# Reordering gate groups, branches and score pairs within a mixer slot of an eight-core decoder trunk

### What does this kernel compute?

```python
for l in range(DEPTH):
    h = rms_norm(x, norm1[l])
    z = h @ w_in[l]
    x_pool, q, k, v, u_s, v_s, gates = jnp.split(z, splits, axis=-1)
    y_a = pool_mixer(x_pool, w_pool[l], pool_scale[l]) @ w_proj_a[l]
    q = apply_rope(rms_norm(q.reshape(B, S, N_Q_HEADS, HEAD_DIM), q_norm[l]), cos, sin)
    k = apply_rope(rms_norm(k.reshape(B, S, N_KV_HEADS, HEAD_DIM), k_norm[l]), cos, sin)
    y_b = swa_attention(q, k, v, sinks[l]) @ w_proj_b[l]        # window 128, blocks of 128
    y_c = spatial_gating(u_s, v_s, w_s[l], b_s[l], sgu_v_norm[l]) @ w_proj_c[l]
    g = jax.nn.sigmoid(gates).reshape(B, S, N_BRANCHES, D_MODEL)
    merged = g[:, :, 0] * y_a + g[:, :, 1] * y_b + g[:, :, 2] * y_c
    x = x + merged @ w_out[l]
    h = rms_norm(x, norm2[l])
    up = causal_dwconv(h @ w_up[l], conv_w[l], conv_b[l])
    gate, val = jnp.split(up, 2, axis=-1)
    x = x + (jax.nn.silu(gate) * val) @ w_down[l]
```

### What does the change do?

Within each slot of a mixer tile TensorE's order changes. Before, each branch follows its own gate group, and the two score pairs of a block lie on either side of the last gate group. After, gate groups 1 and 2 are each issued one branch earlier, and both score pairs lie between branch 1 and branch 2. The programs of the other engines, the banks and the semaphores are as they were.

```diff
@@ -560,15 +560,14 @@
                 gate(l, tau, c, 0)
                 if c - 1 in start:
                     tr(l, start[c - 1])
+                gate(l, tau, c, 1)
                 branch(l, tau, c, 0)
-                gate(l, tau, c, 1)
                 if c - 2 in start:
                     pv(l, start[c - 2])
+                gate(l, tau, c, 2)
                 branch(l, tau, c, 1)
                 if c - 1 in start:
                     qk(l, start[c - 1], 0)
-                gate(l, tau, c, 2)
-                if c - 1 in start:
                     qk(l, start[c - 1], 1)
                 branch(l, tau, c, 2)
                 if c - 3 in start:
```

### Where does the old version spend its time?

The page is one execution under the profiler, slowest core; times in us unless marked ns, Lnnn a source line. Parts: engine busy times, 40 slices in busy tenths (PEclk is TensorE's granted clock), DMA queues, the critical chain, the costliest instruction groups (busy, mean ns, idle before and its releaser), DMA issues.

```text
span 2361.9 us, 38280 instructions; the slowest of 8 cores (2349.5 to 2361.9 us)
## 1 busy us (share of the span) xinstructions
PE 1997.5 (85%) x11861; PEld 1092.2 (46%) x11861; DVE 1405.8 (60%) x2665; ACT 1002.7 (42%) x1844; POOL 168.8 (7%) x150
## 2 busy tenths in 40 slices
PE   1577787888889999999965777878888899999999
PEld 0245444444545445454532444444444455555555
DVE  2545555545549595775924455556554595685955
ACT  2444444443336263453613344444342363463633
POOL 2100000000120000000011000000010200000000
PEclk9679998989999999999986789999999999999999
DMA  9902021101559503021691020101115692113021
GB/s 170 161 9 73 1 81 28 54 28 55 122 99 192 128 1 92 28 65 47 124 182 47 10 64 27 55 28 55 47 34 136 119 188 87 37 51 86 1 58 47
DMA packets 111107, 172.16 MB, mean 73 GB/s; under 512 B 11328, under 2 KB 82240, under 8 KB 110912
## 3 DMA queue, kind: packets, MB, share of 16 engines
q0 software_dynamic: 31280, 63.41, 16.8%
q1 hardware_dynamic: 79632, 106.30, 15.2%
HBM read 198.44 MB, written 34.64 MB: 99 GB/s over the span
## 4 chain that ended last, share of the span: by engine, by line
PE 66%; DVE 13%; issue 9%; ACT 8%; DMA 3%; SPq 1%; DVEq 0%; ACTq 0%
PE ps L511 24%; PE ps L523 11%; PE ps L468 9%; PE ps L369 8%; PE ps L498 5%; PE ps L486 3%; PE ps L351 2%; PE ps L391 2%; DVE acc L967 2%; DVE hF L842 1%; ACT L636 1%; DVE th L935 1%; DVE sqr L870 1%; ACT ex L660 1%; DMA x<-xf 1%
## 5 line engine op out<-in xcount | busy, mean ns | idle before, releaser
L511 PE MATMUL ps<-hF,Wup 128*128 128x438 bf16 (+3 forms) x3520 | 647.5, 342 | 0.0
L967 DVE SCALAR_TENSOR_TENSOR acc<-ps,vecs_s,acc 128x436 f32<-128x436 f32 (+3 forms) x880 | 531.6, 655 | 44.6 <-ACT acc L706 41.7
L706 ACT ACTIVATE acc<-ps,vecs_s 128x436 f32<-128x436 f32 (+3 forms) x440 | 309.0, 704 | 488.6 <-PE ps L511 483.5
L511 PEld LDWEIGHTS ps<-hF,Wup 128*128 128x128 bf16 x3520 | 341.0, 97 | 292.8
L468 PE MATMUL ps<-hM,Wgp 128*128 128x384 bf16 (+2 forms) x2304 | 421.3, 330 | 8.1 <-ACT th L696 8.0
L523 PE MATMUL ps<-gT,Wdn 128*128 128x436 bf16 (+3 forms) x1760 | 328.3, 348 | 29.3 <-DVE xf L985 29.3
L468 PEld LDWEIGHTS ps<-hM,Wgp 128*128 128x128 bf16 x2304 | 226.1, 103 | 165.0 <-issue 46.8
L523 PEld LDWEIGHTS ps<-gT,Wdn 128*128 128x128 bf16 x1760 | 172.6, 99 | 183.4 <-issue 44.8
L696 ACT ACTIVATE th<-ps 128x384 f32<-128x384 f32 (+2 forms) x288 | 131.8, 465 | 290.6 <-PE ps L468 259.2
L935 DVE SCALAR_TENSOR_TENSOR th<-th,ps 128x384 f32<-128x384 f32 (+2 forms) x288 | 149.2, 519 | 175.4 <-PE ps L486 99.9
L369 PE MATMUL ps<-Wtm,hM 128*128 128x512 bf16 (+1 forms) x888 | 190.3, 379 | 8.8 <-DVE qkg L859 8.6
(11 more groups left out here) (121 smaller groups left out, 1680.6 us busy)
## 6 DMA issues: line engine op xcount, KB each, us to landing
Wup<-wup POOLq DMA_DIRECT2D x44, 512.0 KB, 20.1
Wgp<-wgp POOLq DMA_DIRECT2D x16, 1024.0 KB, 30.9
x<-xr SPq DMA_DIRECT2D x80, 192.0 KB, 1.9
Wdn<-wdn POOLq DMA_DIRECT2D x16, 704.0 KB, 73.3
xr<-xw SPq DMA_DIRECT2D x48, 192.0 KB, 4.6
xr<-x SPq DMA_DIRECT2D x48, 192.0 KB, 3.8
xf<-x SPq DMA_DIRECT2D x32, 218.0 KB, 3.4
x<-xf SPq DMA_DIRECT2D x32, 218.0 KB, 2.5
```

What stands on the lines that cost most here:

```text
L511: i = t.matmul(ps[:, b, 0:w], lhsT=m.Wup[j][:, gv, kc, :], rhs=m.hF[:, kc, 0:w], start=(kc == 0), stop=(kc == 7))
L706: a.activation(out=m.acc[:, v % 3, gv, 0:w], in_=ps[:, (2 * v + gv) % 5, 2:2 + w], func=AF.Identity, scale=m.vecs[:, l, 62 + ch * 3 + 2:62 ...
L967: v.scalar_tensor_tensor(out=acc, in0=ps[:, (2 * q + gv) % 5, k:k + w], scalar=m.vecs[:, l, 62 + ch * 3 + k:62 + ch * 3 + k + 1], in1=acc, ...
```

### How fast was the old version?

| | |
|---|---|
| median of 3 runs | 2363.83 us (2362.48 to 2469.35) |
| profiled execution | 2362.99 us; span of its slowest core 2361.9 us |
| TensorE matmul busy | 1997.5 us, 85% |
| VectorE busy | 1405.8 us, 60% |
| ScalarE busy | 1002.7 us, 42% |
| GpSimd busy | 168.8 us, 7% |
| granted TensorE clock, mean of the core | 0.936 |
| chain that ended last | TensorE 66%, VectorE 13%, issue 9%, ScalarE 8%, DMA 3% |

### What was predicted before the run?

TensorE was taken to set the pace in mixer slots that carry a block of the next tile. The terms summed to 2364 + 42 + 25 = 2431 us; the forecast was 2428 us, range 2400 to 2462.

### Faster or slower?

The edit cost 2.7% of the run time.

| | before | after |
|---|---|---|
| median | 2363.15 us (4 runs) | 2425.61 us (2423.94 to 2426.01, 4 runs) |
| ratio | | 1.0267, 95% interval 1.0247 to 1.0288 |
| TensorE matmul busy, slowest core | 1997.5 us | 2025.7 us |
| mean granted TensorE clock, core 2 | 0.936 | 0.922 |
| the same, median of the 8 cores | 0.940 | 0.924 |

The change made the kernel slower by 62 us. In some executions, of either kernel, the cores of one die show a lower clock and take longer; every ratio here leaves those out, so it can differ from the ratio of two plain medians. Both kernels issue the same 38280 instructions; core 2's trace after the change lacks 34 of them, all matmuls. Lines behind the diff are lower by one after the change.

A forecast was written before the change was run, and what follows sets the result against it.

The forecast's parts named there:

- The wait, forecast at 30 x 1.4 = 42 us: Between a block's two score pairs: TensorE's wait for the first exp grows from 0.77 to about 2.2 us in some 30 slots.
- The clock, forecast at some 25 us as the least sure term: Behind the new 2.2 us gaps: half-clock drops slow matmuls about 1.3 us each in two thirds of 30 slots.
- The 1.3 us: Cost of one clock drop behind a gap, from a gate group's 2.77 us instead of 1.47 after a 4 us wait.
- The two thirds: Share of the 30 slots with score pairs in which the new gap should bring a clock drop of about 1.3 us.
- The wait of the transposes for the normed q and k stays: Ahead of each transpose TensorE does the same set of groups as before, so this wait of 94.6 us stays.
- VectorE would lose under 1 us at the end of a tile: At a tile's end two branches come together, costing VectorE under 1 us each, mostly hidden.
- earlier gates help nobody: Gate groups issued earlier in the mixer slots gain nothing, since almost nothing waits for a tanh.
- The strongest way to the other side: New gaps bring no lower clock and later waits take back part: about 2400 us; chance of within 2% 0.21.

### Why was the prediction right?

**The main cause.** With both score pairs of a block back to back, the second pair waits for the first exp with nothing to do. The second pair needs a PSUM bank that the first exp frees, and that exp comes behind a table load of 1.28 us which ScalarE starts only once scores are there, 0.13 to 0.14 us after the end of the pair in the slots read. Before, a gate group of 1.47 us ran in that time and 0.76 us were idle; after, 2.17 us are. Close to that idle time TensorE's granted clock fell from 1.00 to 0.50 in 22 to 27 of the 30 slots, against 3 or 4 before, and this makes up about a third of the loss: 20 of 62 us, an estimate from the kernel with the filled gap. Putting the pairs together in the kernel before, with nothing else moved, gave 2432.7 us (ratio 1.029), the whole loss of the change (1.027). With a gate group put back between the pairs, and all else as changed, the kernel took 2345.9 us.

**The wait, forecast at 30 x 1.4 = 42 us.** The forecast was 1.4 us more idle time in each of 30 slots. Measured 40.0 us: TensorE's wait for the exp went from 33.2 to 73.2 us. The sum worked because it took the interval from pair to pair (2.55 to 2.65 us), which the change left as it was, and took away what would still run inside it. Five of the 35 waits lie at the start of a layer, ahead of the first mixer tile, where the pairs were already back to back; they stayed out of it rightly.

**The clock, forecast at some 25 us as the least sure term.** The forecast was a drop to half clock in two thirds of the 30 slots, at 1.3 us each. The 1.3 us are what the gate group of the earlier trace rows took longer (2.77 against 1.47 us), and the trace of the kernel before has the granted clock at 0.50 there (core 2, columns as for the stages):

```profile
367.40:371.40 4.00, 4.00 (x13) 1.67 (x11) 0.79 (x2) 1.02 (x3) 0.00 (x0) 0.50 0.02 4
```

The two thirds were the author's estimate, with no count behind them. For the transposes the same trace gives one (core 2): of their 20 waits of 4.07 to 5.60 us, 19 had a stretch at half clock begin within the wait or in the 2.5 us behind it, and of 17 of at most 1.22 us none had. For the gaps of 2.2 us the runs give it: in 19 to 24 more of the 30 slots than before, depending on the core, a stretch at half clock began within 2.5 us of the second pair's start. Behind a wait of 2.17 us the 24 projection matmuls of the next slot took 6.17 us instead of 4.49, at a granted clock of 0.50 against 1.00 in 2 us of them; in the mixers the granted clock (a mean over stretches at 1.00 and at 0.50) fell from 0.94 to 0.91 and from 0.92 to 0.88. A core's stretches at half clock went from 48 to 68.5 in the median of the cores, the forecast 20 more, and on the four cores with complete traces TensorE was busy 29 to 38 us longer, 1.4 to 1.7 us for each added stretch. Not all of that reaches the time, which rose by 62 us with 40 of them idle. One thing in the forecast was too narrow: it tied the drops to the small matmuls of the block outputs behind the gap, but in slot 1 of a tile no block outputs follow and the clock fell to 0.50 all the same.

That the idle time causes it is shown by filling the gap: eight matmuls more in each, whose result is thrown away, left the second pair's start where it was, brought the median clock of the cores from 0.924 back to 0.936 (0.940 before the change), and the ratio fell from 1.027 to 1.018, some 20 us. What remained above the kernel before, 1.8% or 43 us, is close to the 40 us of the wait, though some of the added drops remained too (a median of 57 stretches at half clock on a core, against 48 before). Loading the exp table early gives the same account from the other side: 38.4 us less waiting made the kernel 62 us faster, back to the time before (ratio 1.000), so a microsecond of idle time cost about 1.6 here.

On core 2 of the kernel before a load of 1.28 us stands in front of the exps 33 times, and each time the last load before it is one in front of a gelu (L636), of 1.28 us too. Between that gelu and the 150 tanh of gate groups behind it stands no load, and none between the exps and the 114 tanh behind them.

**The wait of the transposes for the normed q and k stays.** Right: 94.6 us before, 89.1 after. In 8 of 12 tiles the gate group issued earlier now stands 0.34 to 0.39 us in the tile's first slot, waiting for the tanh that frees its bank, and the transposes of the slot behind it wait 0.2 instead of 0.7 us. In all the gate groups wait 14.1 us for a tanh against 8.0. That VectorE would lose under 1 us at the end of a tile, where two branches come together, shows as little: the output projections wait 4.7 us in all for the merged branches, against 3.9.

**That earlier gates help nobody** holds as far as it was tested, but the account missed a better order. With the gates ahead and the exp table loaded early, the wait for the exp was as before (34.8 against 33.2 us) and so was the time (ratio 1.000). With the gates ahead and a gate group between the pairs, the kernel was faster than before by 0.8% (ratio 0.990 to 0.994, some 19 us). In the two traces a middle tile of layer 0 takes 101 to 102 us against 104 to 106. That order also puts both branches 1 and 2, six full-width matmuls, between the second pair and the small matmuls of the block outputs. There the kernel before had only two, and gaps of 0.17 to 0.32 us among the block outputs; in one tile a gate group behind them took 2.72 us at a granted clock of 0.51. Within 5 us of the second pair's start a stretch at half clock began in 7 to 11 of the 30 slots before and in 2 in that order. What part of the 19 us each of these has, no run tells.

**The strongest way to the other side** was that the gaps bring no lower clock and later waits take part of them back, about 2400 us. The kernel with the filled gap comes near that case, with most of the clock back (0.936, against 0.924 after the change and 0.940 before) and the later start kept: 2405 us, ratio 1.018 (1.016 to 1.021). So without the lower clock the change would have been at the edge of 2%. Later waits took little back: TensorE's wait for the squares of the norms fell from 89.3 to 81.3 us on core 2 and from 87.6 to 83.4 on core 0.

### What carries over to other kernels?

A group of matmuls that stands between two uses of the same PSUM bank may look as if it could go anywhere, and yet be what fills a wait. Before moving it, look at the interval from the first use to the second and at what else runs in it. Price such a gap on TensorE in two terms, the idle time itself and the slower matmuls behind it; here they were 40 us and some 20 us, the second an estimate from the kernel with the filled gap. Where the wait is in part for a table load, a one-column activation issued ahead of the wait can hide it: here the wait fell from 2.17 to 0.89 us in the slot read, and the whole loss came back (ratio 1.000). Both remedies together, a gate group between the pairs and the table loaded early, were not run.

### What did the runs show of the hardware?

The table load in front of the exp took 1.28 us and lay in the path even where ScalarE had been idle for 2.09 us before it. In the slots read here it began 0.13 to 0.14 us after the score pair had ended, in the kernel before, the changed one and the one with the filled gap. In front of a one-column activation that waits for nothing, the same load of 1.28 us ran beside TensorE's gate group and branch, from 1.55 us ahead of the score pair on.

With an idle gap of 2.05 to 2.45 us (core 2; 2.17 us in the slot read), between two pairs of 64-row score matmuls, TensorE's granted clock fell from 1.00 to 0.50 in the gap or close behind it (within 2.5 us of the second pair's start) in 22 to 27 of 30 slots, depending on the core. With a gap of 0.76 us in the slot read it fell there in 3 or 4 in the kernel before and in 5 to 10 in the one with the filled gap, and with the gap of 0.89 us that the early table load left, in 2.
